# The first norm of a two-block transformer kernel, made before the conditioning products

## The diff under test

The tokens (`xT`, `ctxT`) are requested on SyncE's queue ahead of the first weight units, instead of on ScalarE's queue behind constants and parameters. Squares, sums, roots, reciprocal, spread and multiplication of the first norm (`PLAN[1]`) move into the phase `ada`, ahead of the conditioning products on every engine; the root's activation table is then loaded there too. The multiplication is made for all 512 tokens at once, two instructions of four chunks each, instead of four of 256 tokens. At the old place there remain the gain, a count of 4 given on `norm_scaled`, both preparations of the feed-forward weights, and ScalarE's gain and shift.

```diff
--- before.py
+++ after.py
@@ -576,6 +576,8 @@
 
         @block.sync
         def _(sp):
+            for at, src in ((0, xT), (LAT, ctxT)):
+                sp.dma_start(h[:, :, at:at + LAT], src.rearrange("(c p) t -> p c t", p=P)).then_inc(x_in, 16)
             for u in range(RING):
                 sp.dma_start(ring[:, u, :], stream[u]).then_inc(weights_in[u], 16)
             whole = units // RING
@@ -683,6 +685,10 @@
                 m.then_inc(ada_turned, 1)
 
             def ada(ph):
+
+                first = PLAN[1]
+                norm_sums(first)
+                norm_roots(first, 0)
                 with pe.Fori(0, ph.blocks) as i:
                     for k in range(0, DC, 2):
                         ada_units(ph, 0, k, k, i)
@@ -691,8 +697,9 @@
             def norm(ph):
 
                 s = norm_spec(ph)
-                if ph.at.std:
-                    pe.wait_ge(norm_std, ph.at.std)
+                if ph == PLAN[1]:
+                    return
+                pe.wait_ge(norm_std, ph.at.std)
                 if s.bank == 2 and s.src is h:
                     pe.wait_ge(seven_folded, last_down(ph).at.fold + 3)
                 norm_sums(ph)
@@ -1378,8 +1385,6 @@
 
             act.dma_start(cst[:, :], consts).then_inc(params_in, 16)
             act.dma_start(par[:, :], params).then_inc(params_in, 16)
-            act.dma_start(h[:, :, 0:LAT], xT.rearrange("(c p) t -> p c t", p=P)).then_inc(x_in, 16)
-            act.dma_start(h[:, :, LAT:TOK], ctxT.rearrange("(c p) t -> p c t", p=P)).then_inc(x_in, 16)
             act.wait_ge(params_in, 32)
             act.wait_ge(setup_done, 1)
             act.activation(cond[:, :, 0:4], col("cond", None, 0, 4 * DC).rearrange("p (c j) -> p c j", j=4),
@@ -1391,6 +1396,7 @@
                 act.activation(adarow[:, :], PS[:, bank, :], ACT.Copy).then_inc(ada_row, 1)
 
             def ada(ph):
+                stats(PLAN[1])
                 with act.Fori(0, ph.blocks) as i:
                     ada_copy(ph, 0, i)
 
@@ -1409,7 +1415,7 @@
                 act.activation(std[0:rows, :], PS[0:rows, s.bank, 0:P], ACT.Sqrt, bias=eps[0:rows, :],
                                scale=1.0 / s.dim).then_inc(norm_std, 1)
 
-            def norm(ph):
+            def stats(ph):
                 s = norm_spec(ph)
                 if ph.at.sum:
                     act.wait_ge(norm_sum, ph.at.sum)
@@ -1422,6 +1428,11 @@
                         h_wait(act, ph, c)
                     square(ph, c)
                 std_of(ph)
+
+            def norm(ph):
+                s = norm_spec(ph)
+                if ph != PLAN[1]:
+                    stats(ph)
                 if before_seven(ph):
                     for a, b, cnd in s.pieces:
                         for c in range(ph.chunks):
@@ -1832,6 +1843,14 @@
                    ALU.add).then_inc(ada_done, 1)
 
             def ada(ph):
+                first = PLAN[1]
+                s = norm_spec(first)
+                dve.wait_ge(norm_std, 1)
+                dve.reciprocal(rstd[:, 0, :], std[:, :]).then_inc(norm_rstd, 1)
+                dve.wait_ge(norm_spread, 1)
+                for c in range(0, first.chunks, 4):
+                    link(tt(s.dst[:, c:c + 4, :], s.src[:, c:c + 4, :],
+                            PS[:, s.bank:s.bank + 1, :].broadcast_to([P, 4, TOK]), ALU.mult))
                 with dve.Fori(0, ph.blocks) as i:
                     ada_add(ph, 0, i)
 
@@ -1845,6 +1864,11 @@
                         dve.wait_ge(norm_out, ph.at.nout)
                     link(stt(gain.rearrange("p (c j) -> p c j", j=2), s.scale, 1.0,
                              s.g.rearrange("p (c o) -> p c o", o=1).broadcast_to([P, DC, 2]), ALU.add, ALU.mult))
+                if ph == PLAN[1]:
+                    dve.sem_inc(norm_scaled, 4)
+                    up7_prep(PLAN[2], 0)
+                    up7_prep(PLAN[2], 1)
+                    return
                 dve.wait_ge(norm_std, ph.at.std + 1)
                 rows = ph.tokens // 4
                 place = 0
```

## What the kernel has to compute

```python
def rms_norm(x, g):
    xf = x.astype(jnp.float32)
    y = xf * lax.rsqrt(jnp.mean(xf * xf, axis=-1, keepdims=True) + EPS)
    return (y * g.astype(jnp.float32)).astype(x.dtype)

def modulate(h, shift, scale):
    return h * (1 + scale) + shift

def ffn_half_step(h, shift, scale, gate, g, w_in, w_out):
    a, b = jnp.split(modulate(rms_norm(h, g), shift, scale) @ w_in, 2, axis=-1)
    return h + FFN_RESIDUAL_WEIGHT * gate * ((jax.nn.silu(a) * b) @ w_out)
...
    h, hc = x, ctx
    sc, scc = jax.nn.silu(c), jax.nn.silu(c_ctx)
    for l in range(DEPTH):
...
        mod_l = jnp.split((sc @ w_ada[l] + b_ada[l])[:, None, :], ADA_CHUNKS, axis=-1)
        mod_c = jnp.split((scc @ w_ada[l] + b_ada[l])[None, None, :], ADA_CHUNKS, axis=-1)

        h = ffn_half_step(h, mod_l[0], mod_l[1], mod_l[2], g_ffn1[l], w_ffn1_in[l], w_ffn1_out[l])
        hc = ffn_half_step(hc, mod_c[0], mod_c[1], mod_c[2], g_ffn1[l], w_ffn1_in[l], w_ffn1_out[l])
```

## Baseline

| what | before |
|---|---|
| time, median of 3 runs | 3501.82 us (3496.71 to 3503.38) |
| the profiled execution: its time / its span | 3503.71 us / 3502.0 us |
| TensorE busy | 3383.1 us, 97% of the span |
| VectorE / ScalarE / GpSimd busy | 1352.0 / 678.4 / 42.5 us |
| DMA, mean over the span | 121 GB/s, 422.69 MB |
| TensorE's share of the chain of waits | 90% |
| TensorE busy in 0 to 10, 10 to 20, 20 to 30, 30 to 40, 40 to 50 us | 0.00, 7.44, 6.83, 6.21, 6.41 us |
| granted clock in the same stretches, share of full speed | 1.00, 1.00, 1.00, 0.87, 0.50 |
| TensorE busy in every 10 us from 50 to 110 us | 10.00 us |

### Profiler output for the unedited kernel

The page is one execution under the profiler, slowest core; times in us unless marked ns, Lnnn a source line. Parts: engine busy times, 40 slices in busy tenths (PEclk is TensorE's granted clock), DMA queues, the critical chain, the costliest instruction groups (busy, mean ns, idle before and its releaser), DMA issues.

```text
span 3502.0 us, 43233 instructions
## 1 busy us (share of the span) xinstructions
PE 3383.1 (97%) x16156; PEld 2523.6 (72%) x16156; DVE 1352.0 (39%) x3259; ACT 678.4 (19%) x1440; POOL 42.5 (1%) x82
## 2 busy tenths in 40 slices
PE   7999999989999999999999999999999999999999
PEld 4888865554888878888665888444468888456887
DVE  3444532332544554445343100155445554254100
ACT  2000021441100020000244100255410000255100
POOL 0000000000000000000000000000000000000000
PEclk9999999998999999999998999999999999999999
DMA  6444231452222232222455544412032222421543
GB/s 230 163 150 150 88 117 64 171 199 88 100 90 85 85 118 93 90 85 85 148 204 217 180 150 150 153 66 72 13 127 90 85 90 85 152 90 61 186 151 107
DMA packets 114641, 422.69 MB, mean 121 GB/s; under 512 B 12896, under 2 KB 16096, under 8 KB 112448
## 3 DMA queue, kind: packets, MB, share of 16 engines
q1 hardware_dynamic: 104256, 376.49, 31.0%
q0 software_dynamic: 7872, 41.03, 3.6%
q10 hardware_dynamic: 2368, 3.10, 0.3%
HBM read 419.26 MB, written 1.31 MB: 120 GB/s over the span
## 4 chain that ended last, share of the span: by engine, by line
PE 90%; DVE 3%; ACT 3%; DMA 2%; issue 2%; SPq 0%; DVEq 0%; ACTq 0%
PE PS L814 28%; PE PS L866 17%; PE PS L747 12%; PE PS L927 8%; PE PS L1181 6%; PE PS L1172 3%; PE PS L887 2%; PE PS L669 2%; DMA ring<-stream 2%; PE PS L1017 2%; PE PS L730 1%; PE PS L1099 1%; PE PS L1251 1%; PE PS L1082 1%; PE PS L1262 1%
## 5 line engine op out<-in xcount | busy, mean ns | idle before, releaser
L747 PE MATMUL PS<-xn,ring 128*128 128x256 f32 (+1 forms) x1664 | 423.8, 416 | 4.7 <-DMA ring<-stream 2.6
L747 PEld LDWEIGHTS PS<-xn,ring 128*128 128x128 f32 x1664 | 315.6, 191 | 106.8 <-issue 65.2
L814 PE MATMUL PS<-xn,ring 128*128 128x256 f32 x1312 | 300.6, 382 | 4.5 <-ACT xn L1431 3.2
L814 PEld LDWEIGHTS PS<-xn,ring 128*128 128x128 f32 x1312 | 248.0, 191 | 57.4 <-issue 19.1
L927 PE MATMUL PS<-arena,ring 128*128 (+2 forms) x1120 | 275.6, 409 | 1.6 <-DVE arena L1872 1.6
L1181 PE MATMUL PS<-xn,arena 128*128 128x512 f32 (+1 forms) x640 | 263.7, 538 | 1.4 <-ACT arena L1640 1.4
L927 PEld LDWEIGHTS PS<-arena,ring 128*128 128x128 f32 x1120 | 215.8, 193 | 60.4 <-issue 34.0
L866 PE MATMUL PS<-xn,ring 128*128 128x256 f32 x752 | 223.6, 379 | 0.0
L866 PE MATMUL PS<-arena,ring 128*128 128x256 f32 x784 | 202.1, 380 | 0.3
L866 PE MATMUL PS<-xn 128*128 128x256 f32 x752 | 193.0, 379 | 0.0
L1447 ACT ACTIVATE arena<-PS 128x256 f32<-128x256 f32 x82 | 31.0, 382 | 814.2 <-PE PS L814 814.2
(11 more groups left out here) (265 smaller groups left out, 4331.0 us busy)
## 6 DMA issues: line engine op xcount, KB each, us to landing
ring<-stream SPq DMA_DIRECT2D x716, 512.0 KB, 3.4
arena<-pair_m POOLq DMA_DIRECT2D x8, 1536.0 KB, 7.1
arena<-pair_n POOLq DMA_DIRECT2D x8, 1024.0 KB, 5.1
mix<-gate_sums POOLq DMA_DIRECT2D x32, 256.0 KB, 4.3
mix<-head_w POOLq DMA_DIRECT2D x16, 320.0 KB, 3.4
mix<-na_bias POOLq DMA_DIRECT2D x8, 512.0 KB, 3.9
h<-xT ACTq DMA_DIRECT2D x1, 1024.0 KB, 21.0
h<-ctxT ACTq DMA_DIRECT2D x1, 1024.0 KB, 32.8
```

The source lines that it names most:

```text
L747: m = pe.matmul(PS[:, bank, 0:tokens], ring[:, s, k * P:(k + 1) * P], xn[:, k, 0:tokens], start=k == 0, stop=k == DC - 1)
L814: m = pe.matmul(out, weights, moving, start=k == 0, stop=k == 3)
```

## A guess before measuring

The prediction took the start to be bound by transfers. The first feed-forward product starting 9.6 us earlier, less half a microsecond to one for a queue gap and lower clock, gave 3493 us, range 3488 to 3499.

## Measured

New time over old: 0.9976, so close to no change.

| what | before | changed |
|---|---|---|
| time, median of 9 runs each | 3499.55 us (3496.16 to 3503.38) | 3490.45 us (3484.97 to 3497.25) |
| the profiled execution: time / span | 3503.71 / 3502.0 us | 3497.25 / 3495.6 us |
| TensorE busy | 3383.1 us, 97% | 3379.2 us, 97% |
| VectorE / ScalarE / GpSimd busy | 1352.0 / 678.4 / 42.5 us | 1351.8 / 678.2 / 42.4 us |
| DMA, mean over the span | 121 GB/s, 422.69 MB | 121 GB/s, 422.69 MB |

The ratio is 0.9976, with a 95% interval of 0.9965 to 0.9986. Timed once more in another series (11 runs, beside 21 of the kernel before) the changed kernel had 0.9983, 0.9974 to 0.9992. By means the two series give 8.5 us (3499.9 - 3491.4) and 5.3 us (3498.4 - 3493.1). The two intervals overlap, and over both series together (20 runs against 30) the means differ by 6.5 us, 0.19%. The two kernels do the same work; only the start is arranged differently.

What follows compares the result with a forecast made beforehand.

Steps and rivals of the forecast that it cites:

- The start is bound by transfers: Kernel start, about 4 to 42 us: the queues were taken to move close to 400 GB/s without a gap.
- the norm's chain of 8.6 us: First norm, first square to spread: 8.6 us, to run ahead of the conditioning products and end at about 21 us.
- TensorE is busy without a break from the first product on: After the first feed-forward product: TensorE never waits, so the kernel's end should move with the start.
- The tokens are in at some 12 us: Token transfers at the start: with about 3.8 MB before or beside them, they land at some 12 us.
- The norm's chain ends as the ring fills: Weight ring at the start: its eight units have landed at about 21 us, so the queues should hardly run dry.
- the last conditioning unit lands at about 34 us as before: Last of sixteen conditioning units: same bytes ahead of it, so still about 34 us, with the gain ready at 37.6 us.
- The first product starts 0.74 us behind the first shift: First feed-forward product: 0.74 us after ScalarE's first shift, at about 38.4 us, 9.6 us earlier.
- Half a microsecond to one for a gap and a lower clock: Deduction from the 9.6 us at the start, for a short queue gap and a lower clock at the restart.
- 3493 us, 8.8 us faster than 3501.8: Whole kernel: forecast time 3493 us, range 3488 to 3499, against a base of 3501.8 us.
- the 0.2% that was given 0.71: Whole kernel: chance 0.71 of being faster by over 0.2%; within 0.2% had 0.26, slower 0.03.
- The slower end: Start: tokens landing at 25 us or later leave the ring full and queues idle, about 3504 us; slower had chance 0.03.

## Review

### Why the prediction was right, and which of its steps was wrong

The main cause of the gain is that the first norm, up to its multiplication, no longer stands between the last conditioning unit and the first feed-forward product. From that landing to that product it was 13.95 us before and 4.37 us after, 9.6 us less. From there TensorE is busy without a break to 400 us, and the difference was carried on: a norm's root that started at 622.62 us before started at 618.85 and 615.04 us in two traces of the changed kernel, 3.8 and 7.6 us earlier. When ScalarE was given 4.3 us of unused work just ahead of the first shift, the product began at 46.28 us instead of 42.94 and the kernel was level with the one before, ratio 1.0002 (0.9992 to 1.0011). So the gain hangs on this start, within the 3 us that this interval leaves. Neither half of the change does it alone: with only the tokens' requests put ahead of the weights the time was 3499.25 us, ratio 1.0002 (0.9993 to 1.0012), and with only the norm put ahead it was 3502.27 us, ratio 1.0011 (1.0002 to 1.0021).

Not all of the 9.6 us arrives. The last conditioning unit lands later: at 38.57 and 36.71 us in two traces of the changed kernel, 34.03 before. That gives back 4.5 or 2.7 us and leaves 5.0 or 6.9 at the first product. Over two series the kernel gained 8.5 and 5.3 us between means.

- *The start is bound by transfers, and the norm's chain of 8.6 us can be taken out of the way.* Right. The chain took 8.5 us from first square to first conditioning product (13.98 to 22.51), now ahead of the conditioning.
- *TensorE is busy without a break from the first product on, so the end should move with it.* Too strong. It holds to 400 us (100.00 us busy in every 100 from 100 us on, in the kernel before). Later TensorE waits again: from 700 to 800 us it was busy for 85.7 us before. Stretches at half clock from 780 us on move the end by several us from one execution to the next.
- *The tokens are in at some 12 us.* Nearly: 13.90 us. Rates were 349 to 395 GB/s from 3.75 to 12.5 us where 393 to 429 had been read before.
- *The norm's chain ends as the ring fills, so the queues should hardly run dry, and the last conditioning unit lands at about 34 us as before.* This step failed. Eight units and the 3.8 MB of other data are 8.0 MB; at the rates of the kernel before, these would have been in at 22.7 us, not 21. The ring was full at about 23.3 us with no request outstanding (two thirds of the slice from 22.5 us were moved). The first refill was requested only at 24.67 us, 2.2 us after TensorE's first use of the ring, since it needs two units used. The prediction allowed half a microsecond to one for all of this. One slice of 1.25 us moved nothing and the next 108 GB/s, and a second dip to 210 GB/s followed at 27.5 us, whose cause stays open. The ninth and tenth units landed 3.7 and 3.1 us behind the ones ahead of them instead of 1.3, which is 4.2 of the 4.5 us by which the last unit was late. In a second execution the spread's products took 1.16 us instead of 2.08, the refill went out at 22.92 us, and the last unit was late by 2.7 us.

  With the first block's products put ahead of the norm, TensorE released slots while the first units landed: the last unit then came at 35.40 and 36.07 us in two traces, and timed side by side that kernel's mean was 3.7 us below the changed one's. In that kernel another wait binds, which the prediction had not seen either: the last unit may be requested only when the second block's first product has run. That was at 31.48 and 32.77 us, and the transfers fell to 216 and to 33 GB/s. In the changed kernel the same request, at 30.05 us, cost nothing: from 30 us until the unit landed the transfers ran at 390 to 423 GB/s.
- *The first product starts 0.74 us behind the first shift, at 38.4 us, 9.6 us earlier.* The 0.74 held (42.19 to 42.94). The start was 42.94 us in one trace and 41.08 in the other.
- *Half a microsecond to one for a gap and a lower clock.* Mis-sized. The late last unit alone was 2.7 to 4.5 us. The clock came on top in one trace: the 32 first products took 9.79 us at a granted clock of 0.66 from 40 to 50 us, where the other trace had 7.50 us at 1.00. Before they had taken 8.66 us.
- *3493 us, 8.8 us faster than 3501.8.* The medians were 3490.45 and 3493.49, each in the range of 3488 to 3499. That the number fits so well is in part luck. The sum starts from 3501.8 us, the median of three runs; more runs of the same kernel gave 3499.55, 3497.63 and 3498.82 us (9, 27 and 21 runs). A base that was 2 to 4 us too high made up for a gain that was too small: the first product that needs all tokens started 3.9 us earlier in one trace and 8.0 us in the other, and not 8.8. Whether the gain is above the 0.2% that was given 0.71 is not settled: the two series have 0.24% and 0.17%, and together 0.19%.
- *The slower end, with the tokens landing at 25 us or later.* It did not happen, but it is real. With the norm ahead and the tokens requested as before, they landed at 24.11 us, the queues stood still for almost 9 us, and the time was 3502.27 us, ratio 1.0011 (1.0002 to 1.0021).

The row for the weights' stream, from the profile's page of the changed kernel, bears on the gap:

```profile
ring<-stream SPq DMA_DIRECT2D x716, 512.0 KB, 3.4
```

The median unit needs 3.4 us from issue to landing, and at 400 GB/s only 1.3 us of that is moving. An estimate from these two is that some 2.1 us are lost whenever the queue was let run empty. The kernel with the norm ahead and the late tokens bears it out: its refill was requested at 32.89 us to empty queues, and up to 33.75 us only 13 GB/s had moved. The Trainium skill, "DMA: Bandwidth & Descriptors", section "Anatomy of one DMA — SWDGE (gpsimd) path", gives about 2.0 us of fixed cost for a DMA of GpSimd's queue; the trace has nearly the same on SyncE's.

### What to carry to other kernels

Work that needs no weights may go ahead of the first weights, but the engine that frees the ring must not stand behind it for longer than the ring takes to fill: here 8 slots and some 3.8 MB of other data were in at about 23.3 us, and a first use at 22.51 us was already too late, as the refill was requested 2.2 us behind it. Look also for the last request of the stage, not only the first: with the first block's products ahead of the norm, the last unit waited for a use that stood behind the norm (requested at 31.48 and 32.77 us, landed at 35.40 and 36.07). Moving a transfer forward was worth nothing alone (1.0002) and moving its user forward without it cost time (1.0011); only the pair gained. A gain this small is best read from a trace ahead of the next change of the clock: at 622 us the changed kernel was 3.8 and 7.6 us ahead and the same kernel with ScalarE's unused work ahead of the shift 0.2. At the end of the traces the latter was 8.1 us ahead, and the changed kernel in its first trace only 6.5.

### What the runs showed of the hardware that was not expected

One kernel's runs lie over 12 us (3484.97 to 3497.25 us), and the time goes with the mean granted clock of TensorE: 0.992 in the shortest, 0.989 in the longest. The kernel before had a mean of 3501.5 us in 5 runs at 0.988 and of 3495.1 us in 5 runs at 0.991. At one and the same clock, 0.990, means were 3497.2 us before (9 runs) and 3492.7 us changed (3 runs) in two earlier series, and 3497.4 (9 runs) and 3491.3 us (2 runs) in the series side by side: 4.5 and 6.1 us, between the 3.8 and 7.6 us by which the two traces are ahead at 622 us. These are few runs.

The two levels can be read from durations where the clock column cannot show them. The eight spread products took 2.08 us in the kernel before, where the column has 0.50 for 40 to 50 us. In the first trace of the changed kernel they also took 2.08 us, though the column reads 1.00 for 20 to 30 us; in its second trace it was 1.16 us. In both traces of the changed kernel TensorE had done nothing before them but the norm's sums. The Trainium skill, "TensorE: Matmul & The Clock Gate", section "Part 1: The HAM clock gate", says that the throttled state is the default and that activity releases it. The 2.08 us of the first trace agree with that; the second trace, at the full level after the same sums, shows that the same instructions at the same place meet either level.

Requested together with the weights, the tokens' 1 KB rows got a small share of the queues: before, one 512 KB unit landed every 1.70 us (308 GB/s) out of 400 GB/s, and the context tokens took 32.8 us. Requested first, they took 12.5 us.
